# Inverse roots as powers on GpSimd, a split residual update and reordered constant matmuls in a hybrid encoder trunk

### What does this kernel compute?

```python
def layer_norm(x, g, b):
    xf = x.astype(jnp.float32)
    mu = jnp.mean(xf, axis=-1, keepdims=True)
    xc = xf - mu
    var = jnp.mean(xc * xc, axis=-1, keepdims=True)
    return (xc * lax.rsqrt(var + LN_EPS) * g + b).astype(x.dtype)

# end of ssd_mixer: y is (b, s, 2048), G = 4 groups
    yg = y.reshape(b, s, G, SSD_D_INNER // G)
    yg = yg * lax.rsqrt(jnp.mean(yg * yg, axis=-1, keepdims=True) + RMS_EPS)
    y = (yg.reshape(b, s, SSD_D_INNER) * norm_w).astype(x.dtype)
    return y @ w_out

# each layer
        x = layer_norm(ALPHA * x + mix, ln_mix_g[i], ln_mix_b[i])
        ffn = moe_ffn(x, router_w, router_bias, moe_w_gate[i], moe_w_up[i], moe_w_down[i])
        x = layer_norm(ALPHA * x + ffn, ln_ffn_g[i], ln_ffn_b[i])
```

### What does the change do?

- The roots: VectorE adds the epsilon (in the scan in place of the copy out of PSUM, in the norms as an operation of its own after the aggregate), GpSimd raises to the power -0.5, and ScalarE's square roots, VectorE's reciprocals and ScalarE's warming Exp go. GpSimd does this for all eight norms and all eight group factors.
- `group_sum` is called for one token tile at a time: tile 0 in iteration c % 4 == 1 as before, tile 1 in the next, after that one's products.
- Constant matmuls: before, ten between the transposes of the two tiles. After, for norms of even n in `turn_x(n)` (behind the experts) ten ahead of tile 0 and none between, for odd n (behind a mixer) fourteen ahead and four between; those ahead write ps[3].

```diff
@@ -58,7 +58,7 @@
 UPP = 6
 MOE_RING = 2 * UPP
 CAP = CH
-DENSE = 10
+DENSE = ((10, 0), (14, 4))
 NP = NE // 2
 NQ = NE // 4
 SEL_BANKS = (2, 3, 1, 2)
@@ -95,9 +95,8 @@
         ln_gb = sb("ln_gb", [P, 2, D])
         ln_t = sb("ln_t", [P, 2 * DEPTH, 2, KT])
         nmr = sb("nmr", [P, TT])
-        eps_t = sb("eps_t", [P, 1])
         rms = sb("rms", [P, NG, TT])
-        warm = sb("warm", [P, 2 * DEPTH])
+        minus_half = sb("minus_half", [P, TT])
         lower = sb("lower", [P, 4, 4])
         win_at = sb("win_at", [1, 4])
         ident = sb("ident", [P, P])
@@ -391,9 +390,9 @@
             def turn_x(n):
 
                 for tt in range(TT):
-                    if n > 0 and tt == 1:
-                        for _ in range(DENSE):
-                            pe.matmul(ps[4][:, :], ones_r[:, :], triu_r[:, :].unsqueeze(1).to_broadcast([P, 4, P]), start=True, stop=True)
+                    if n > 0:
+                        for _ in range(DENSE[n % 2][tt]):
+                            pe.matmul(ps[3 + tt][:, :], ones_r[:, :], triu_r[:, :].unsqueeze(1).to_broadcast([P, 4, P]), start=True, stop=True)
                     if n > 0:
                         pe.wait_ge(S["xn_a"], TT * (n - 1) + tt + 1)
                     elif tt == 0:
@@ -864,8 +863,6 @@
                 if n == 0:
                     act.wait_ge(S["lnt_in"], 16)
                 for tt in range(TT):
-                    act.wait_ge(S["ln_stats"], TT * n + tt + 1)
-                    act.activation(rs[:, tt:tt + 1], mv[:, tt, 1:2], ACT.Sqrt, bias=eps_t[:, 0:1]).then_inc(S["ln_root"], 1)
                     if n == 2 * DEPTH - 1:
                         continue
                     act.wait_ge(S["ln_rs"], TT * n + tt + 1)
@@ -874,8 +871,6 @@
                         src = x[:, tt, c] if n % 2 == 0 else ps[4 + 2 * tt + half][:, :]
                         ins = act.activation(x[:, tt, c], src, ACT.Identity, scale=rs[:, tt:tt + 1], bias=nmr[:, tt:tt + 1])
                     ins.then_inc(S["xn_a"], 1)
-                if n % 2 == 0:
-                    act.activation(warm[:, n:n + 1], rs[:, 0:1], ACT.Exp)
 
             def ssd(L):
                 j = occ[L]
@@ -933,10 +928,6 @@
                     act.activation(dec[:, h % HB, 0:T], o[:, 0:T], ACT.Exp, bias=dts[:, 7, h:h + 1])
                     act.activation(dec[:, h % HB, T:SC], o[:, T:SC], ACT.Exp, bias=dts[:, 7, NH + h:NH + h + 1]).then_inc(S["dec_sb"], 1)
 
-                def root(g):
-                    act.wait_ge(S["ss_sb"], NG * j + g + 1)
-                    act.activation(rms[:, g, :], rms[:, g, :], ACT.Sqrt, bias=eps_t[:, 0:1]).then_inc(S["ss_root"], 1)
-
                 def operand(c):
                     lhs_high(L, sz, c, "y2_sb", j * CT_X + c + 1, par_nw(j, c))
                     if c % 2 == 0:
@@ -947,8 +938,6 @@
                 decay(0)
                 decay(1)
                 for c in range(CT_X):
-                    if c % 4 == 1 and c > 1:
-                        root(c // 4 - 1)
                     if c >= 3:
                         tile_high(L, 2 * N_SPLIT[SSD] + c - 1)
                     for h in (2 * c + 2, 2 * c + 3):
@@ -962,7 +951,6 @@
                         operand(c - 1)
                 tile_high(L, 2 * N_SPLIT[SSD] + CT_X - 1)
                 operand(CT_X - 1)
-                root(NG - 1)
 
             def attention(L):
                 m = att[L]
@@ -1208,11 +1196,11 @@
 
                 def moments(tt, ins):
                     link(ins)
-                    dve.bn_aggr(mv[:, tt, :], st[:, tt, :, :]).then_inc(S["ln_stats"], 1)
+                    link(dve.bn_aggr(mv[:, tt, :], st[:, tt, :, :]))
+                    dve.tensor_scalar(rs[:, tt:tt + 1], mv[:, tt, 1:2], EPS, None, ALU.add).then_inc(S["ln_stats"], 1)
 
                 def factors(tt):
                     dve.wait_ge(S["ln_root"], TT * n + tt + 1)
-                    link(dve.reciprocal(rs[:, tt:tt + 1], rs[:, tt:tt + 1]))
                     dve.scalar_tensor_tensor(nmr[:, tt:tt + 1], mv[:, tt, 0:1], -1.0, rs[:, tt:tt + 1], ALU.mult, ALU.mult)\
                         .then_inc(S["ln_rs"], 1)
 
@@ -1353,27 +1341,25 @@
                     dve.wait_ge(S["ss_ps"], NG * j + g + 1)
                     if g < NG - 1:
                         dve.wait_ge(S["y_ps"], j * NH + 8 * g + 10)
-                    dve.tensor_copy(rms[:, g, :], ps[(pg0 + 2) % 4][:, T:T + TT]).then_inc(S["ss_sb"], 1)
+                    dve.tensor_scalar(rms[:, g, :], ps[(pg0 + 2) % 4][:, T:T + TT], EPS, None, ALU.add).then_inc(S["ss_sb"], 1)
 
                 def factor(g):
                     dve.wait_ge(S["ss_root"], NG * j + g + 1)
-                    link(dve.reciprocal(rms[:, g, :], rms[:, g, :]))
-
-                def group_sum(g):
+
+                def group_sum(g, tt):
 
                     if g == 0:
                         dve.wait_ge(S["x_scaled"], j + 1)
-                    for tt in range(TT):
-                        if tt == 0:
-                            dve.wait_ge(S["g_tt0"], (NG - 1) * j + g + 1)
-                        else:
-                            dve.wait_ge(S["tile_used"], out0(L) + 4 * g + 4)
-                        for half in range(2):
-                            c = slice(half * 512, half * 512 + 512)
-                            if g > 0:
-                                dve.wait_ge(S["g_sum"], 12 * j + 4 * (g - 1) + 2 * tt + half + 1)
-                            dve.scalar_tensor_tensor(x[:, tt, c], ps[4 + 2 * tt + half][:, :], rms[:, g, tt:tt + 1], x[:, tt, c],
-                                                     ALU.mult, ALU.add).then_inc(S["g_sum"], 1)
+                    if tt == 0:
+                        dve.wait_ge(S["g_tt0"], (NG - 1) * j + g + 1)
+                    else:
+                        dve.wait_ge(S["tile_used"], out0(L) + 4 * g + 4)
+                    for half in range(2):
+                        c = slice(half * 512, half * 512 + 512)
+                        if g > 0:
+                            dve.wait_ge(S["g_sum"], 12 * j + 4 * (g - 1) + 2 * tt + half + 1)
+                        dve.scalar_tensor_tensor(x[:, tt, c], ps[4 + 2 * tt + half][:, :], rms[:, g, tt:tt + 1], x[:, tt, c],
+                                                 ALU.mult, ALU.add).then_inc(S["g_sum"], 1)
 
                 dve.wait_ge(S["cb_sb"], NG * (j + 1))
                 products(0)
@@ -1386,14 +1372,15 @@
                     for h in (2 * c + 2, 2 * c + 3):
                         if h < NH:
                             products(h)
-                    if c % 4 == 1 and c > 1:
-                        factor(c // 4 - 1)
+                    if c % 4 == 2 and c > 2:
+                        group_sum(c // 4 - 1, 1)
                     if c >= 3:
                         tile_low(L, 2 * N_SPLIT[SSD] + c - 1)
                     if c >= 1:
                         lhs_low(L, sz, c - 1, par_nw(j, c - 1))
                     if c % 4 == 1 and c > 1:
-                        group_sum(c // 4 - 1)
+                        factor(c // 4 - 1)
+                        group_sum(c // 4 - 1, 0)
                 gating(CT_X - 1)
                 tile_low(L, 2 * N_SPLIT[SSD] + CT_X - 1)
                 lhs_low(L, sz, CT_X - 1, par_nw(j, CT_X - 1))
@@ -1587,7 +1574,7 @@
             pool.iota(rank[:, :], pattern=[[-1, NE]], base=NE, channel_multiplier=0, allow_small_or_imprecise_dtypes=True).then_inc(S["consts"], 1)
 
             pool.iota(win_at[0:1, :], pattern=[[CAP, 4]], base=1, channel_multiplier=0, allow_small_or_imprecise_dtypes=True).then_inc(S["consts"], 1)
-            pool.memset(eps_t[:, :], EPS).then_inc(S["consts"], 1)
+            pool.memset(minus_half[:, :], -0.5).then_inc(S["consts"], 1)
             pool.memset(lower[:, :, :], 1.0).then_inc(S["pool_step"], 1)
             pool.wait_ge(S["pool_step"], 1)
             pool.affine_select(out=lower[:, :, :], in_=lower[:, :, :], compare_op=ALU.is_ge, fill=0.0, base=-1,
@@ -1621,6 +1608,10 @@
                         pool.wait_ge(S["bc_ps"], j * NH + h - 3)
                     pool.tensor_copy(heads4[0:2 * NH, h % 4, :], pick[:, h:h + 1].to_broadcast([2 * NH, P])).then_inc(S["heads_sb"], 1)
 
+                def root(g):
+                    pool.wait_ge(S["ss_sb"], NG * j + g + 1)
+                    pool.tensor_tensor(rms[:, g, :], rms[:, g, :], minus_half[:, :], ALU.pow).then_inc(S["ss_root"], 1)
+
                 def gated(c):
 
                     pool.wait_ge(S["yd_sb"], j * CT_X + c + 1)
@@ -1639,7 +1630,16 @@
                     for h in (2 * c + 4, 2 * c + 5):
                         if h < NH:
                             select(h)
+                    if c % 4 == 0 and c > 0:
+                        root(c // 4 - 1)
                     gated(c)
+                root(NG - 1)
+
+            def norm(n):
+
+                for tt in range(TT):
+                    pool.wait_ge(S["ln_stats"], TT * n + tt + 1)
```

(3 more changed lines are left out.)

### Where does the old version spend its time?

The page is one execution under the profiler, slowest core; times in us unless marked ns, Lnnn a source line. Parts: engine busy times, 40 slices in busy tenths (PEclk is TensorE's granted clock), DMA queues, the critical chain, the costliest instruction groups (busy, mean ns, idle before and its releaser), DMA issues.

```text
span 1419.5 us, 18961 instructions
## 1 busy us (share of the span) xinstructions
PE 1284.3 (90%) x7302; PEld 910.7 (64%) x7302; DVE 639.0 (45%) x1272; ACT 577.5 (41%) x1065; POOL 83.7 (6%) x161
## 2 busy tenths in 40 slices
PE   7999888899988888999899888999899989889996
PEld 7999766644476456544598447654399986665442
DVE  4986565511264436112451444311379766562114
ACT  3554654432254334322341334322255546643321
POOL 2000232000010000000000000000000003310000
PEclk9999899999997569999999559999999998989998
DMA  7455203799922007799392215699634440176991
GB/s 282 152 178 176 92 21 141 291 369 418 393 89 90 0 18 308 278 421 420 138 270 99 42 53 218 256 408 420 269 122 175 160 168 31 60 286 241 412 420 64
DMA packets 47229, 299.67 MB, mean 211 GB/s; under 512 B 6755, under 2 KB 10019, under 8 KB 12067
## 3 DMA queue, kind: packets, MB, share of 16 engines
q1 hardware_dynamic: 44864, 291.00, 52.4%
q0 software_dynamic: 1984, 7.01, 2.2%
q10 hardware_dynamic: 290, 0.44, 0.1%
HBM read 295.81 MB, written 2.62 MB: 210 GB/s over the span
## 4 chain that ended last, share of the span: by engine, by line
PE 80%; DVE 6%; issue 6%; ACT 5%; POOL 2%; DMA 1%; ACTq 0%; DVEq 0%; POOLq 0%
PE ps L422 21%; PE ps L715 16%; PE ps L742 8%; PE ps L697 5%; PE ps L752 4%; PE ps L434 3%; PE ps L563 3%; PE ps L605 2%; PE ps L641 2%; PE ps L624 2%; PE ps L396 2%; PE ps L623 1%; POOL sz L1627 1%; DVE tile_lo L1165 1%; PE ps L406 1%
## 5 line engine op out<-in xcount | busy, mean ns | idle before, releaser
L422 PE MATMUL ps<-xt_parts,tile_hi 128*128 128x256 f32 x1696 | 316.2, 287 | 8.4 <-DVE xt_parts L1131 4.2
L422 PEld LDWEIGHTS ps<-xt_parts,tile_hi 128*128 128x128 f32 x1696 | 270.4, 195 | 10.9 <-issue 5.1
L854 ACT ACTIVATE tile_hi<-ring 128x1024 fp32r<-128x1024 f32 x154 | 162.6, 1059 | 215.8 <-PE ps L422 165.2
L1165 DVE TENSOR_TENSOR tile_lo<-ring,tile_hi 128x1024 fp32r<-128x1024 f32 x154 | 188.8, 1227 | 122.4 <-ACT tile_hi L854 121.9
L422 PE MATMUL ps<-xt_parts,tile_lo 128*128 128x256 f32 x848 | 242.3, 286 | 0.0
L715 PE MATMUL ps<-ring,xg 128*64 128x512 f32 x1024 | 225.4, 592 | 0.0
L715 PEld LDWEIGHTS ps<-ring,xg 128*64 128x64 f32 x1024 | 73.3, 137 | 144.3 <-issue 142.7
L422 PEld LDWEIGHTS ps<-xt_parts,tile_lo 128*128 128x128 f32 x848 | 165.3, 195 | 0.0
L1549 DVE TENSOR_TENSOR y_lo<-ps,y_hi 128x512 fp32r<-128x512 f32 x64 | 44.3, 692 | 194.6 <-ACT y_hi L1078 194.6
L742 PE MATMUL ps<-ring,hT 128*64 128x512 f32 x512 | 116.9, 598 | 3.8 <-ACT hT L1073 3.8
L563 PE MATMUL ps<-tile_hi,lhs_parts 128*128 128x512 f32 x256 | 100.0, 435 | 19.5 <-DVE x L1375 13.8
(11 more groups left out here) (249 smaller groups left out, 1824.0 us busy)
## 6 DMA issues: line engine op xcount, KB each, us to landing
ring<-in_moe_w SPq DMA_DIRECT2D x192, 1024.0 KB, 9.7
ring<-in_ssd_w_in SPq DMA_DIRECT2D x40, 1024.0 KB, 4.9
ring<-in_ssd_w_out SPq DMA_DIRECT2D x16, 1024.0 KB, 4.8
ring<-in_ca_w_in SPq DMA_DIRECT2D x12, 1024.0 KB, 12.3
ring<-in_swa_w_in SPq DMA_DIRECT2D x6, 1024.0 KB, 12.0
ring<-in_swa_w_out SPq DMA_DIRECT2D x4, 1024.0 KB, 4.9
ring<-in_ca_w_out SPq DMA_DIRECT2D x4, 1024.0 KB, 5.0
ln_gb<-in_ln_ffn_g POOLq DMA_DIRECT2D x4, 512.0 KB, 4.3
```

What stands on the lines that cost most here:

```text
L422: t = pe.matmul(ps[pg % 4][:, c * T:c * T + T], w[:, c, k * P:k * P + P], xt_parts[:, part, k, :], start=i == 0 and m == 0, stop=i == KT - ...
L854: act.activation(hi, w, ACT.Copy).then_inc(S["tile_hi"], 1)
L1165: dve.tensor_tensor(lo, w, hi.bitcast(F32), ALU.subtract).then_inc(S["tile_lo"], 1)
```

### What were the times without the change?

| what | value |
|---|---|
| median of 3 runs | 1420.81 us (1418.57 to 1421.46) |
| the profiled execution's own time | 1421.28 us |
| its span | 1419.5 us |
| mean granted TensorE clock | 0.914 of full |
| busy: PE / PEld / DVE / ACT / POOL | 1284.3 / 910.7 / 639.0 / 577.5 / 83.7 us |
| chain of waits by engine | PE 80%, DVE 6%, issue 6%, ACT 5%, POOL 2% |
| PE waiting at L563 (output projection of the scan) for DVE's x at L1375 | 13.8 us, 6 times, longest 2.3 |
| PE waiting at L406 (transposes) for ACT's x at L875 | 20.4 us, 7 times, longest 3.2 |
| ScalarE table loads at L938 (Sqrt, scan) / at L933 (Exp, scan) | 8 of 1283 ns / 8 of 1283 ns |
| ScalarE table loads at L868 (Sqrt, norms) | 6 of 1283 ns |
| square roots at L868 / at L938 | 16 of 294 ns / 8 of 296 ns (medians) |
| reciprocals at L1215 / at L1360 | 16 of 164 ns / 8 of 159 ns (medians) |
| constant matmuls at L396 | 70, busy 26.0 us |

### What was predicted before the run?

TensorE was taken to bound the kernel. The terms 13.8 + 7.2 + 9.9 - 5.6 made 25.3 us saved, of which 24 were taken, giving 1397 us, between 1386 and 1413.

### Faster or slower?

Faster: a run takes 1.7% less time than it did.

The changed kernel takes 1395.21 us (median of 4 runs, 1392.96 to 1398.24) against 1420.16 us before: a ratio of 0.9826, with a 95% interval of 0.9804 to 0.9848. The profiled execution has a span of 1393.6 us, 25.9 less than before.

The account below looks back on a forecast made before the run.

Parts of the forecast that it names:

- Scan: In six scan groups TensorE's 2.3 us wait, from ScalarE's table loads, goes and tile 0 restarts early: 13.8 us won.
- Norms behind the mixers and the experts: Constant matmuls moved ahead of tile 0 win 1.8 us behind four mixers (7.2) and 3.3 behind three experts (9.9).
- Power: In the norms, GpSimd's power and hand-over cost 0.35 us more than the root: 4.9 us, plus 0.7 in the last.
- A lower clock after the moved matmuls: Behind the moved constant matmuls TensorE might be granted a lower clock; a smaller risk, given no size or chance.

### Why was the prediction right in the total and wrong in some of its terms?

The main cause of the measured 25 us is the scan: the two stretches from the first to the last sum of squares fell from 145.9 to 128.8 us, and the kernel with only the scan's part of the change took 1405.8 us against 1420.4, 14.5 us less. The norms with their moved constant matmuls won 15.3 us more, of which the expert stages behind them gave back 11.7. These add up to 20.8 of the 25.9 us between the two profiles.

- **Scan: TensorE waits 2.3 us in each of six groups because of ScalarE's table loads; with them gone, and with tile 0 let in ahead of tile 1, 13.8 us of waiting are won.** Right in direction, wrong in its working, and the size came near by luck. Those waits did not go: they fell from 13.8 us to 8.0 us, two of 0.67 us in each group. Yet the scans won 17.1 us: 9.7 us of idle time, these 5.8 among them, and 7.4 us that are not waits at all. TensorE's busy time for the same matmuls fell from 61.0 and 62.6 us to 58.1 twice, at a granted clock of 1.00 instead of 0.95 and 0.93. The prediction put its price on one chain, through ScalarE's table. With ScalarE's roots gone but the sum whole the scans won only 4.1 us; with the sum split but the roots on ScalarE, 5.9; both together, 17.1. For a second chain stood behind the first: 2.72 us of sum on VectorE, then the gating, GpSimd's multiply (2.57 us with the whole sum, 0.98 with the split one) and its copies, with a wait of 2.20 us on TensorE. With either part undone waits of 2.2 us or more remained, and the clock stayed at 0.95. The Trainium skill ("ScalarE activation tables: per-element evaluation and per-set limits", the section on what a function is on this engine) puts two functions of different sets one load of 1283 ns apart; the traces agree to the nanosecond, and yet taking all these loads out of the scan was worth only a part.
- **Norms behind the mixers and the experts: 7.2 and 9.9 us from the constant matmuls, less the power.** Right in mechanism: moved ahead, the matmuls no longer hold back tile 1's transposes. Net, 4.4 and 7.8 us were forecast and 5.1 and 10.2 measured. A part of the gain that was not forecast, and that no run sets apart, is the clock inside the norms, 0.79 to 0.81 before and 1.00 after.
- **Power: 0.35 us more than the root for each tile, 5.6 us in all.** The power took 0.55 us against the root's 0.29, and the chain grew by 0.3 us. But it was paid only behind the mixers and at the end: with the roots back on ScalarE three norms behind mixers took 0.6 us less each (6.10 instead of 6.70 twice, 7.15 instead of 7.76) and the last stretch 11.38 instead of 11.87, but the three behind the experts the same (16.83 and 16.81), since there ScalarE is busy with tile 0 when the root of tile 1 falls due. With 0.6 us also for the norm behind the first scan, which a late table load hides in that run, the power cost 2.9 us. What it saves was no term of the sum: in the same run with the roots back, the load for the warming Exp made TensorE wait 0.87 us longer in each of the four expert stages, 3.5 us, and the norm behind the first scan took 1.3 us longer by the load of Sqrt's table. By the profile of that run, with the matmuls moved, the powers paid for themselves in the norms.
- **A lower clock after the moved matmuls: named a smaller risk, no term of the sum.** This step failed: the term was put at nothing without a reason. The expert stages grew by 11.7 us, more than the norms behind the experts won. In layer 0 the granted clock in the two stretches of 4 us that began 2 us behind the last transpose fell from 0.77 and 0.80 to 0.69 and 0.50. That the constant matmuls do it is shown from both sides: with ten constant matmuls between the tiles again the four stages went from 560.0 to 551.6 us, and with fourteen there instead of four to 550.1 us.
- **Where the total came out right all the same.** The scan gave 3.3 us more than forecast, norms 3.1 more, all other stretches 5.1 us that nobody forecast, and the expert stages took 11.7 back. The forecast of 24 us was met by errors that cancel, which is luck.

What stays open: of the 5.1 us, 2.3 lie ahead of the first projection matmul (20.83 us after the start before, 18.49 after), in a product of 32 small matmuls that the change does not touch. Of eight profiles three start the projection at 20.8 to 20.9 us and five at 18.1 to 18.5, and two kernels that differ only in the counts of the later constant matmuls lie on both sides, so it is laid to no part of the change. Another 2.4 lie in two stretches behind norms of the experts, chunked attention and the last layer's work ahead of its scan, where the granted clock rose from 0.78 to 0.80 and from 0.96 to 0.97. That a wait of over 2 us is what lowers the clock in the scan is read from four traces and was not tested by itself; in the kernel before, the lower level came behind five of the six waits of 2.3 us. GpSimd's stretched multiply was not tested by itself either.

### What carries over to other kernels?

Where a wait has two chains behind it of nearly the same length, undoing one shows little; look for what the engine would wait for next, ahead of summing the waits of the first. Constant matmuls that fill a wait are part of what the next stage runs at: when they are moved, price the granted clock in the stretch behind them, not only the wait. A table load that is hidden can come into the open when the load ahead of it goes or when what covered it is moved (1.3 us for Sqrt behind the first scan, 0.9 us in each expert stage for Exp), so move all uses of the function or see who loads its table next.

### What did the hardware show?

- GpSimd's power on one column of 128 partitions took 0.54 to 0.57 us, on two columns 0.69 to 0.74 us; from VectorE's add to it there were 0.09 us, and back to VectorE 0.03 us.
- TensorE's granted clock stood at its lower level for 4 us of a stretch in which the profile has TensorE busy without a gap (4.00 of 4.00 us, 21 narrow matmuls, clock 0.50), so a stretch that looks full can still be slow.
- One multiply on GpSimd, of 256 columns, showed 0.74, 0.98 or 2.57 us by what VectorE did beside it. Its neighbours stretch too: VectorE's two products took 1.56 us beside the multiply of 0.98 us, and 1.02 us beside the one of 2.57.
- A load of ScalarE's table took 1283 ns each time, 42 times before and 18 times after, and the root behind it started 0.02 us after its end (240.23 + 1.28 and 241.53).
